# A token-shift projection stage in rounds of four PSUM banks, with a ring of 14 inputs and the low parts on VectorE

**Trace summary.** How to read it: one execution, slowest core, us unless ns; L and a number is a source line. 1 busy time by engine, 2 the same in 40 slices (tenths; PEclk the granted TensorE clock), 3 DMA queues, 4 the chain that set the end, 5 groups by cost and what they waited for, 6 DMA issues and landing times. The chain is left out here.

```text
span 2109.6 us, 30210 instructions; the slowest of 8 cores (2084.9 to 2109.6 us)
## 1 busy us (share of the span) xinstructions
PE 1750.6 (83%) x12797; PEld 1453.2 (69%) x12797; DVE 1054.8 (50%) x1438; ACT 653.7 (31%) x1052; POOL 511.7 (24%) x356
## 2 busy tenths in 40 slices
PE   2989999999999999978598936688888863598698
PEld 1777787788888887757476734466666753598697
DVE  6554324343443425368978522545545517743454
ACT  4323212121222212134545302334444343112243
POOL 2152322332223312102425441211111106300000
PEclk9987799999999999988798956577777875559899
DMA  5142211221022210233232080011111101112794
GB/s 180 32 123 58 60 26 34 60 61 40 21 60 60 60 40 21 61 80 102 48 86 64 35 270 31 12 30 23 24 24 24 37 11 35 45 23 73 238 301 155
DMA packets 193064, 146.05 MB, mean 69 GB/s; under 512 B 91823, under 2 KB 173871, under 8 KB 192930
## 3 DMA queue, kind: packets, MB, share of 16 engines
q1 hardware_dynamic: 187634, 126.42, 21.6%
q0 software_dynamic: 5296, 17.71, 2.6%
HBM read 124.10 MB, written 19.99 MB: 68 GB/s over the span
## 5 line engine op out<-in xcount | busy, mean ns | idle before, releaser
L108 PE MATMUL f_up<-l_x_hi,f_w_hi 128*128 128x512 f32 x704 | 284.9, 405 | 3.7 <-DVE f_t L891 3.7
L109 PE MATMUL f_up<-l_x_lo,f_w_hi 128*128 128x512 f32 x704 | 284.1, 403 | 0.0
L110 PE MATMUL f_up<-l_x_hi,f_w_lo 128*128 128x512 f32 x704 | 283.8, 403 | 0.0
L882 DVE TENSOR_TENSOR f_up<-f_up,l_rstd 128x1024 f32<-128x1024 f32 x44 | 54.1, 1230 | 291.4 <-PE f_up L110 291.4
L108 PEld LDWEIGHTS f_up<-l_x_hi,f_w_hi 128*128 128x128 f32 x704 | 136.5, 194 | 36.6 <-issue 4.5
L110 PEld LDWEIGHTS f_up<-l_x_hi,f_w_lo 128*128 128x128 f32 x704 | 136.4, 194 | 32.3
L109 PEld LDWEIGHTS f_up<-l_x_lo,f_w_hi 128*128 128x128 f32 x704 | 136.5, 194 | 32.3 <-issue 0.3
L108 PE MATMUL f_dn<-f_a_hi,f_wo_hi 128*128 128x512 f32 x352 | 140.6, 399 | 15.2 <-DVE l_h L905 8.4
L784 POOL TENSOR_TENSOR f_w_lo<-l_ff_w,f_w_hi 128x1024 fp32r<-128x1024 f32 x42 | 107.5, 2579 | 180.2 <-ACT f_w_hi L711 180.2
L719 ACT ACTIVATE f_t<-f_up,l_taps 128x1024 f32<-128x1024 f32 x44 | 53.1, 1207 | 314.7 <-DVE f_up L882 314.7
L109 PE MATMUL f_dn<-f_a_lo,f_wo_hi 128*128 128x512 f32 x352 | 139.2, 396 | 0.0
(11 more groups left out here) (550 smaller groups left out, 3719.5 us busy)
## 6 DMA issues: line engine op xcount, KB each, us to landing
l_ff_w<-ffn_in SPq DMA_DIRECT2D x44, 512.0 KB, 7.5
l_ff_w<-ffn_in SPq DMA_DIRECT2D x22, 1024.0 KB, 12.7
f_wo<-ffn_out SPq DMA_DIRECT2D x11, 1024.0 KB, 6.0
l_ff_wo<-ffn_out SPq DMA_DIRECT2D x11, 1024.0 KB, 15.1
l_mix_w<-w_rkv SPq DMA_DIRECT2D x16, 512.0 KB, 4.1
fn_x<-fnet_fold SPq DMA_DIRECT2D x8, 512.0 KB, 6.2
fn_xr<-x_feat SPq DMA_DIRECT2D x8, 512.0 KB, 4.9
scr_h<-l_h SPq DMA_DIRECT2D x8, 512.0 KB, 3.8
```

Source lines behind the costliest of these rows:

```text
L108: pe.matmul(out, whi, xhi, start=first, stop=False)
L109: pe.matmul(out, whi, xlo, start=False, stop=False)
L110: return pe.matmul(out, wlo, xhi, start=False, stop=last)
L882: dve.tensor_tensor(flat, flat, rstd[:, :], ALU.mult).then_inc(s_scl, 1)
```

**Timings so far.**

| | us |
|---|---|
| time, median of 3 runs | 2103.64 (2099.24 to 2233.09) |
| profiled execution | 2111.36, span of its slowest core 2109.6 |
| spans of the 8 cores in it | 2084.9 to 2109.6 |
| TensorE busy | 1750.6 (83% of the span) |
| VectorE busy | 1054.8 (50%) |
| ScalarE busy | 653.7 (31%) |
| GpSimd busy | 511.7 (24%) |

**Computes.**

```python
def mix(i):
    return h + d_prev * mu[0, i] + d_next * mu[1, i]

k = f32(mix(1) @ w_rkv[1])
v = f32(mix(2) @ w_rkv[2])
xw, xa, xg = mix(3), mix(4), mix(5)
lw = jnp.einsum('zbsr,zrd->zbsd', jnp.tanh(jnp.einsum('bsd,zdr->zbsr', xw, w1)), w2)
...
la = jnp.einsum('zbsr,zrd->zbsd', jnp.einsum('bsd,zdr->zbsr', xa, a1), a2)
...
def conv_ffn(h, w_in, conv_w, conv_b, w_out):
    u = h @ w_in
    u = shift_prev(u) * conv_w[0] + u * conv_w[1] + shift_next(u) * conv_w[2] + conv_b
    gate, val = jnp.split(u, 2, axis=-1)
    return (jax.nn.silu(gate) * val) @ w_out
```

**Patch.** Each half of k and of v is now two rounds of four banks that go over the same eight inputs; the rounds alternate between banks 0 to 3 and 4 to 7, and the w and a groups use the last bank of the set whose turn it is. `emptied` lists after which input each round is emptied; ScalarE's and VectorE's programs take it out there. The last two groups change places. The ring holds 14 inputs, with slots given out by the order of their release. The low parts of the inputs move from GpSimd to VectorE, which makes them one input behind; GpSimd keeps only the scatters. Weights come through three buffers, and the first four slices of k's weights are loaded and split at the end of the feed-forward. The tanh result is written twice, to its destination and in place in PSUM, and the reversal reads PSUM; w and a share one buffer.

```diff
+READY = 4
...
+                sp.wait_ge(s_wlo, 2 * FT)
+                for k in range(2, READY):
+                    sp.dma_start(next_raw[k], next_w[k * P:(k + 1) * P, :]).then_inc(s_next, 16)
...
+                act.wait_ge(s_up, 2 * FT)
+                act.wait_ge(s_ahead, 16 * len(ahead))
+                act.wait_ge(s_next, 16 * (READY - 2))
+                for k in range(READY):
+                    act.copy(n_hi[:, k, :], next_raw[k]).then_inc(s_nexthi, 1)
...
                 gather(KT - 1)
+
+                def split_next(k):
+                    dve.wait_ge(s_nexthi, k + 1)
+                    dve.tensor_tensor(n_lo[:, k, :], next_raw[k], f32(n_hi[:, k, :]), ALU.subtract)
+
+                split_next(0)
+                split_next(1)
                 inverse_by_token(dve, s_std, by_token, idn, diag, s_diag)
+                split_next(2)
+                split_next(3)
...
-    RX, RY, RS, LEAD = 12, 4, 4, 3
-    groups = [("k", 0), ("w", 0), ("k", 1), ("w", 1), ("v", 0), ("a", 0), ("v", 1), ("a", 1)]
+    RX, RY, RS, RW = 14, 4, 4, 3
+    gens = [("k", 0), ("w", 0), ("k", 1), ("w", 1), ("v", 0), ("a", 0), ("a", 1), ("v", 1)]
+    rounds = [("k", 0, 0), ("k", 0, 1), ("w", 0, None), ("k", 1, 0), ("k", 1, 1), ("w", 1, None),
+              ("v", 0, 0), ("a", 0, None), ("v", 0, 1), ("a", 1, None), ("v", 1, 0), ("v", 1, 1)]
+    emptied = [9, 18, 19, 30, 36, 37, 46, 49, 60, 62, 64, 64]
...
+        low = b.sb("low", [P, S])
...
+        raw = [w[:, 0, :], w[:, 1, :], b.sb("w2", [P, D])[:, :]]
...
-        steps = [(g, k) for g in range(len(groups)) for k in range(KT)]
-
-
-        banks = [[7, 0, 1, 2, 3, 4, 5, 6] if job in wide else [7] for job, _hf in groups]
-        left, turns = {}, {}
-        for g, (job, _hf) in enumerate(groups):
-            for i in banks[g]:
-                left[g, i] = len(left) + 1
+        steps = [(g, k) for g in range(len(gens)) for k in range(KT)]
+        of_gen = [[r for r, (job, hf, _part) in enumerate(rounds) if (job, hf) == gen] for gen in gens]
+
+        slot, freed, ends = [], [], [0] * RX
+        for g, k in steps:
+            i = min(range(RX), key=lambda q: ends[q])
+            slot.append(i)
+            freed.append(ends[i])
+            ends[i] = KT * of_gen[g][-1] + k + 1
+
+        split_at = {KT * gens.index(("v", 0)) + k: KT * of_gen[gens.index(("k", 1))][-1] + k + 1 for k in range(KT)}
+
+        takes = {}
+        for r, n in enumerate(emptied):
+            takes.setdefault(n - 1, []).append(r)
+
+        banks, users = [], {}
+        sets = 0
+        for job, hf, part in rounds:
+            if part is None:
+                banks.append([4 * (sets % 2) + 3])
+            else:
+                banks.append([4 * (sets % 2) + i for i in range(4)])
+                sets += 1
+        left, turns, stored = {}, {}, {}
+        emitted = 0
+        for r, (job, _hf, _part) in enumerate(rounds):
+            for i in banks[r]:
+                emitted += 2 if job == "w" else 1
+                left[r, i] = emitted
+                if job in wide:
+                    stored[r, i] = len(stored)
                 if job != "v":
-                    turns[g, i] = len(turns) + 1
-
-        takes = {min(KT * (g + 2) + LEAD, len(steps)) - 1: (g, g + 1) for g in range(0, len(groups), 2)}
...
                     act.wait_ge(s_y, 2 * n + 2)
-                    after(act, s_pe, n - RX + 1)
-                    act.copy(x_hi[:, n % RX, :], y[:, n % RY, :]).then_inc(s_hi, 1)
-
-                m = [0]
-
-                def take(g):
-                    job, hf = groups[g]
-                    act.wait_ge(s_pe, KT * (g + 1))
-                    for i in banks[g]:
+                    after(act, s_pe, freed[n])
+                    act.copy(x_hi[:, slot[n], :], y[:, n % RY, :]).then_inc(s_hi, 1)
...
+                def take(r):
+                    job, hf, _part = rounds[r]
+                    act.wait_ge(s_pe, KT * (r + 1))
+                    for i in banks[r]:
                         if job in wide:
+                            m = stored[r, i]
+                            if m < KEYS + RS:
+                                after(act, s_st[m % RS], 16 * (m // RS))
                             else:
+                                act.wait_ge(s_put[m % RS], 16 * ((m - KEYS) // RS))
+                            act.copy(out[:, m % RS, :], ps[:, i, :]).then_inc(s_ev, 1)
                         else:
+                            dst = low[:, hf * HALF:(hf + 1) * HALF]
+                            if job == "w":
+                                act.activation(dst, ps[:, i, :], ACT.Tanh).then_inc(s_ev, 1)
+                                act.activation(ps[:, i, :], ps[:, i, :], ACT.Tanh).then_inc(s_ev, 1)
+                            else:
+                                act.wait_ge(s_hid, 16)
+                                act.copy(dst, ps[:, i, :]).then_inc(s_ev, 1)
+
+                uppers = 0
+                for n, (g, k) in enumerate(steps):
+                    job, hf = gens[g]
+                    j = KT * (wide.get(job, 0) - 1) + k
+                    if hf == 0 and j >= READY:
+                        act.wait_ge(s_w[j % RW], 16 * ((j - READY) // RW + 1))
+                        if job == "v":
+                            act.wait_ge(s_pe, split_at[n])
+                        act.copy(w_hi[:, k, :], raw[j % RW]).then_inc(s_whi, 1)
+                    if k == 0 and job in "wa" and hf == 0:
+                        act.wait_ge(s_lw, 16 * ("wa".index(job) + 1))
+                        if job == "a":
+                            act.wait_ge(s_pe, KT * (of_gen[gens.index(("w", 1))][-1] + 1))
+                        act.copy(l_hi[:, :, :], lw[:, :, :]).then_inc(s_lhi, 1)
+                    if n == 0:
+                        act.wait_ge(s_own, 2)
+                    if g == 0:
+                        act.wait_ge(s_hn, k + 1)
+                    after(act, s_lo, n - RY + 1)
+                    act.activation(y[:, n % RY, :], hn[:, k, hf * HALF:(hf + 1) * HALF], ACT.Copy,
+                                   scale=own[:, mix_of[job] - 1, k:k + 1]).then_inc(s_sc, 1)
+
+                    upto = n if n in takes else n - 1
+                    while uppers <= upto:
+                        upper(uppers)
+                        uppers += 1
+                    for r in takes.get(n, ()):
+                        take(r)
...
-                def lower(n):
-                    pool.wait_ge(s_hi, n + 1)
-                    pool.tensor_tensor(x_lo[:, n % RX, :], y[:, n % RY, :], f32(x_hi[:, n % RX, :]),
-                                       ALU.subtract).then_inc(s_lo, 1)
...
+                def lower(n):
+                    dve.wait_ge(s_hi, n + 1)
+                    dve.tensor_tensor(x_lo[:, slot[n], :], y[:, n % RY, :], f32(x_hi[:, slot[n], :]),
+                                      ALU.subtract).then_inc(s_lo, 1)
...
+                    if n < KT - 2:
+                        norm(n + 2)
+                    j = KT * (wide.get(job, 0) - 1) + k
+                    if hf == 0 and j >= READY:
+                        dve.wait_ge(s_whi, j - READY + 1)
+                        dve.tensor_tensor(w_lo[:, k, :], raw[j % RW], f32(w_hi[:, k, :]), ALU.subtract).then_inc(s_wlo, 1)
                     if k == 0 and job in "wa" and hf == 0:
+                        dve.wait_ge(s_lhi, "wa".index(job) + 1)
+                        dve.tensor_tensor(l_lo[:, :, :], lw[:, :, :], f32(l_hi[:, :, :]), ALU.subtract).then_inc(s_llo, 1)
+                    upto = n if n in takes else n - 1
+                    while lowers <= upto:
+                        lower(lowers)
+                        lowers += 1
+                    if n == 2 * KT:
...
-                    for done in takes.get(n, ()):
-                        turn(done)
+                    for r in takes.get(n, ()):
+                        turn(r)
...
+                last = {}
+                for r, (job, hf, part) in enumerate(rounds):
+                    g = gens.index((job, hf))
+                    for k in range(KT):
+                        n = KT * g + k
+                        if not part:
+                            pe.wait_ge(s_lo, n + 1)
+                            if job in wide and hf == 0:
+                                after(pe, s_wlo, KT * (wide[job] - 1) + k + 1 - READY)
+                            elif job not in wide:
+                                pe.wait_ge(s_llo, "wa".index(job) + 1)
+                        xh, xl = x_hi[:, slot[n], :], x_lo[:, slot[n], :]
+                        for i in banks[r]:
+                            if k == 0 and i in last:
+
+                                if (last[i], i) in turns:
+                                    pe.wait_ge(s_turn, turns[last[i], i])
+                                else:
+                                    pe.wait_ge(s_ev, left[last[i], i])
+                            if job == "v":
```

(182 more changed lines are left out.)

**Forecast.** TensorE bounds the stage only in part: matmuls need 192 of 253 us, the rest is waits and half-speed stretches. 31, 149, 21 and 18 us make 219, 34 less; predicted 2070 us, range 2053 to 2092.

**After the run.** The kernel now needs 1.4% less time.

| | before | after |
|---|---|---|
| time, median, us | 2101.44 (4 runs) | 2071.09 (4 runs) |
| ratio, 95% interval | | 0.9863 (0.9831 to 0.9895) |
| first to last matmul of the projections, median of 8 cores, us | 251.1 | 217.8 |
| whole projection stage, median of 8 cores, us | 266.0 | 236.2 |

One of the four executions of before, at 2233.09 us, fell in a slower state of the chip; the ratio goes by the other three, whose median is 2099.24 us. By that the kernel is 28 us faster, 29 by the ratio (22 to 35), which is less than 2%. The whole stage is counted from VectorE's first small operation in it (on `own`) to GpSimd's first operation of the next stage, on each core by itself; it is 29.9 us shorter, which is about the whole gain. No core's stage lies more than 5 us from its median.

The account below looks back on a forecast made before the run.

Parts of the forecast that it names:

- The theory that each part needs the other: Projection stage: VectorE's pace per input and the wait for an emptied bank both count, and neither part suffices without the other.
- The wait for bank 7: TensorE, w group: 22.4 us in one piece until bank 7 is emptied; two bank sets remove it.
- GpSimd's subtraction slows VectorE: Second neighbour addition: 0.75 us alone, 1.84 beside GpSimd; with the low part on VectorE an input costs 2.05, not 2.55.
- The sum: First to last matmul of the projections: 31, 149, 21 and 18 us, together 219, 34 less than 253.
- k's first round: Half the matmuls per input, so it runs at VectorE's pace: 31 us instead of 21.
- 18 us of waits: Estimate for waits on a set's last bank and the first a group's inputs, both paced by VectorE.
- 34 us of gain: Matmuls of the projection stage: 219 us in place of 253.
- The ends of the stage: The tail from the last matmul to the next stage, 12 us, stays.
- the weight slices split earlier: Four weight slices, split before the stage: the splitting falls into idle time.
- The way to the other side: ScalarE blocks at an emptying, TensorE at half clock: 21 us per round, three give 2133 us; slower: chance 0.06.

**Why the prediction was right.**

**The main cause.** The projection stage got 30 us shorter because TensorE stands less in it: on one core 41.7 us between its first and last matmul before, 13 after. Two things did that. VectorE delivers an input every 2.05 us in place of some 2.55, since GpSimd no longer subtracts beside it, and TensorE no longer stands while banks are emptied. Alone, the low parts on VectorE in the old arrangement of eight banks made the stage's matmuls 18.3 us shorter; the new rounds, bank sets, ring and early weights, with the low parts left on GpSimd, made them 9.3 us shorter; both together 33.3. So the two mostly add up, and 5.7 us are owed to their combination. For the whole stage the figures are 12.1, 4.8 and 29.9 us, which leaves 13; but some 6.5 of those come of the start, since either part alone holds up the first matmul more (10.4 and 8.8 us behind the stage's first VectorE operation, medians of the 8 cores) than both do (7.5; before it was 5.1). The theory that each part needs the other therefore held only in part. Why the combination saves its 5.7 us is argued, not shown: two sets hide the emptying only if VectorE gets to the place in its program where a round is emptied before the next round wants the bank. In favour of it, TensorE waited 20.1 us for the banks of the narrow w and a groups with the low parts on GpSimd, and 4.8 with both parts.

**The wait for bank 7.** The prediction put 22.4 us of TensorE's idle time down to the w group's wait for the only bank it uses, in which the k group ahead of it sums as well. Right: after the change no wait for an emptied k bank is left. With all rounds in one set of banks 22.3 us of waits for emptying come back; other waits shrink, and the stage is 19.8 us longer.

**GpSimd's subtraction slows VectorE.** The prediction read from two lines of the old timeline that an addition takes 0.75 us alone and 1.84 beside GpSimd, and that taking over a 0.6 us subtraction is therefore cheaper for VectorE. Right: all 64 additions took 0.75 us and the subtraction 0.68 in length (0.60 from its start to the next). The kernel before with nothing but the low parts moved to VectorE had the same 0.75 us in all 64, where the median had been 1.84; and an extra subtraction on GpSimd that nobody waits for made the changed stage's matmuls 50.2 us longer, on another and slightly slower chip. So the mechanism is shown, not only argued. The Trainium skill's page "SBUF — State Buffer", section "Who interferes with whom", says that a VectorE operation with two inputs in SBUF contends with a GpSimd operation that reads SBUF, over a shared port pair that is an exclusive lock. The trace agrees: with the low parts on GpSimd all 47 additions of over 1 us on one core ended 0.53 to 0.56 us after a subtraction of GpSimd had ended.

**The sum.** The prediction gave 219 us from the first matmul to the last, and it was 217.8. It counted 31 us for k's first round, which runs at VectorE's pace, 170 us of matmuls at full pace for the rest and, as an estimate, 18 us of waits. Measured on one core: the first round took 28 us, from 949.9 to about 977.5, and the other 768 matmuls 190 us to 1168. At 20 us for 90 they need 171, so waits, and matmuls at a lower granted clock behind them, took 19. The errors of 3 and 1 us partly cancel. That the time, 2071.09 us, came within 1.1 us of the 2070 is partly luck: 34 us of gain were forecast and 28 measured. The 253 us for before were those of one core, where the median core has 251.1; the start of the stage, below, was left out; and the 2103.64 us that the gain was taken from are 4 us above the 2099.24 that the ratio goes by.

**The ends of the stage.** The prediction left them unchanged. From the last matmul's start to the next stage it was 11.7 us on the page's core of after and 12.5 on that of before. The start was missed: the first matmul now stands 7.6 us after the stage's first VectorE operation, against 5.1, because between the two VectorE now does three normalisations, the additions of two inputs and the low part. These 2.5 us and the 3 us by which the first round was shorter than forecast are in part the same work, done ahead of the first matmul and not behind it. That the weight slices split earlier would fall into idle time was right: from the last addition of the stage ahead to this stage's first VectorE operation it was 14 us before and after.

**The way to the other side** was a ScalarE program that blocks at an emptying and starves TensorE at half clock. It did not come. ScalarE's wait for rounds to end, in the kernel after:

```profile
ACT mp_out L1132 <- PE mp_ps L111: 43.3, 4, 19.7
```

Of these 43.3 us, 36.3 (16.6 and 19.7) came after ScalarE's work on the last input, where they starve nobody, and the granted clock of the stage was 0.97 against 0.91 before. Held elsewhere ScalarE does cost something: with a ring of 12 in place of 14 it waited 16.8 us for slots, and the stage's matmuls took 5.2 us more.

What stays open: the four weight slices that are split in the stage ahead were not tried by themselves, nor the exchange of the last two groups; their share of the gain is not known.

**What to carry to other kernels.**

When a wait for an emptied bank and the pace of the engine that empties it stand in one stage, price them together, and look at the start of the stage apart: here the two gave 18 and 9 us of the matmuls' time alone and 33 together, but only 12 and 5 us of the whole stage, since either alone held up the first matmul. Before work is given to GpSimd to relieve VectorE, look in the timeline at VectorE's two-input operations beside it: here 1.1 us were lost there to spare VectorE a subtraction of 0.68 us, so the relief was a loss. For a single stage, times of that stage on all cores tell differences of 5 us that whole runs leave uncertain.

**What the runs showed of the hardware.**

Beside a subtraction of GpSimd, VectorE's operation does not run slower so much as end later: with the low parts on GpSimd in the changed kernel, all 47 additions of over 1 us on one core, 0.75 us long otherwise, ended 0.53 to 0.56 us after GpSimd's subtraction. The slowing can be mutual and does not choose one operation: with a subtraction that nobody waits for, in one pair GpSimd's took 1.53 us in place of 1.29 and VectorE's neighbour 1.75 in place of 0.68. GpSimd's scatters did not have this effect. The timeline of after, VectorE and then GpSimd:

```profile
1121.97 0.75 DVE L1229 SCALAR_TENSOR_TENSOR mp_y<-l_h,l_mu,mp_y 128x511 f32<-128x511 f32 x1
1122.64 0.75 DVE L1225 SCALAR_TENSOR_TENSOR mp_y<-l_h,l_mu,mp_y 128x512 f32<-128x512 f32 x1
...
1121.82 0.97 POOL L1181 DMA_INDIRECT scr_vt<-mp_out,mp_place  x1 [0.27 <-issue]
```

Both additions that ran beside the scatter took their usual 0.75 us, and no second addition of the changed kernel took more than 0.753, though 8 scatters fell in that time.

A short wait of TensorE cost more than its length. In the kernel after it stood still for 3.82 us ahead of the matmul at 1010.80 us. That matmul, and the stretches behind it (length, then busy us and instructions of PE, PEld, DVE, ACT, POOL; granted clock, DMA share, GB/s):

```profile
1010.80 0.50 PE L109 MATMUL mp_ps<-mp_x_hi,l_x_hi 128*128 128x512 f32 x1 [3.82 <-DVE mp_low L1199]
...
1010.80:1015.20 4.40, 4.40 (x12) 3.53 (x13) 4.29 (x7) 2.85 (x5) 0.00 (x0) 0.61 0.00 2
1015.20:1035.00 19.80, 19.80 (x89) 16.34 (x88) 19.43 (x30) 12.25 (x21) 0.00 (x0) 1.00 0.01 1
```

The granted clock was 0.61 over 4.4 us, mostly at the lower level of 1.2 GHz, and then 1.00 again. 12 matmuls took 4.40 us, where the pace of 89 in 19.80 makes 2.67, so the wait of 3.82 us cost some 1.7 us more than itself.
